# Summing the squares of an RMS norm: GpSimd adds before TensorE sums, one weight tile later

**Profiler page.** How to read it: one execution, slowest core, us unless ns; L and a number is a source line. 1 busy time by engine, 2 the same in 40 slices (tenths; PEclk the granted TensorE clock), 3 DMA queues, 4 the chain that set the end, 5 groups by cost and what they waited for, 6 DMA issues and landing times. The chain is left out here.

```text
span 1997.4 us, 36637 instructions
## 1 busy us (share of the span) xinstructions
PE 1880.0 (94%) x15694; PEld 1290.6 (65%) x15706; DVE 834.0 (42%) x1697; ACT 639.5 (32%) x1221; POOL 53.2 (3%) x58
## 2 busy tenths in 40 slices
PE   6899999999997998899999999989899999999996
PEld 6889998889996887744444434468775444444443
DVE  5767776767774566411111111145734111111112
ACT  4555555565554332211111111143313111111112
POOL 0500000500000000000000000000000000000000
PEclk9999999999999999999999999999999999999998
DMA  7245554245532335599999999633339999999992
GB/s 280 85 150 190 188 190 165 89 152 191 184 145 68 96 97 211 235 414 426 427 426 428 426 427 427 284 121 109 108 142 415 427 427 427 426 426 427 427 428 107
DMA packets 54139, 540.29 MB, mean 270 GB/s; under 512 B 8624, under 2 KB 9552, under 8 KB 16464
## 3 DMA queue, kind: packets, MB, share of 16 engines
q1 hardware_dynamic: 53968, 537.83, 67.1%
HBM read 536.76 MB, written 1.05 MB: 269 GB/s over the span
## 5 line engine op out<-in xcount | busy, mean ns | idle before, releaser
L2795 PE MATMUL experts_psG<-places_gu,experts_xc 128*64 128x512 f32 x1344 | 297.6, 593 | 8.5 <-DMA places_gu<-in_moe_up 8.5
L439 DVE TENSOR_TENSOR ring_low<-ring_raw,ring_high 128x1024 fp32r<-128x1024 f32 x180 | 222.5, 1247 | 100.8 <-ACT ring_high L433 100.7
L2795 PEld LDWEIGHTS experts_psG<-places_gu,experts_xc 128*64 128x64 f32 x1344 | 97.1, 137 | 201.8 <-issue 184.3
L568 PE MATMUL ffn_ps<-first_x_split,ring_high 128*128 128x512 f32 x616 | 220.6, 396 | 0.3
L2724 DVE SCALAR_TENSOR_TENSOR experts_yc_low<-experts_psD,experts_slot_gate,experts_yc_high 128x512 fp32r<-128x512 f32 x64 | 48.0, 751 | 388.1 <-ACT experts_yc_high L2759 388.1
L433 ACT ACTIVATE ring_high<-ring_raw 128x1024 fp32r<-128x1024 f32 x180 | 186.7, 1051 | 68.6 <-PE ffn_ps L570 30.9
L569 PE MATMUL ffn_ps<-first_x_split,ring_low 128*128 128x256 f32 x704 | 183.4, 281 | 0.0
L2714 DVE TENSOR_TENSOR experts_sig<-experts_sig,experts_psG 128x256 f32<-128x256 f32 x64 | 27.0, 421 | 360.1 <-ACT experts_sig L2747 360.1
L2795 PE MATMUL experts_psG<-weights_gu,experts_xc 128*64 128x512 f32 x704 | 158.1, 599 | 5.6 <-DMA weights_gu<-in_moe_up 5.6
L2747 ACT ACTIVATE experts_sig<-experts_psG 128x256 f32<-128x256 f32 x64 | 24.6, 384 | 414.6 <-PE experts_psG L2795 414.6
L569 PEld LDWEIGHTS ffn_ps<-first_x_split,ring_low 128*128 128x128 f32 x704 | 132.1, 188 | 7.1
(11 more groups left out here) (510 smaller groups left out, 3294.1 us busy)
## 6 DMA issues: line engine op xcount, KB each, us to landing
ring_raw<-in_w SPq DMA_DIRECT2D x90, 1024.0 KB, 4.8
places_gu<-in_moe_gate SPq DMA_DIRECT2D x42, 2048.0 KB, 28.3
places_gu<-in_moe_up SPq DMA_DIRECT2D x42, 2048.0 KB, 29.7
places_d<-in_moe_down SPq DMA_DIRECT2D x32, 2048.0 KB, 28.6
weights_gu<-in_moe_gate SPq DMA_DIRECT2D x22, 2048.0 KB, 27.1
weights_gu<-in_moe_up SPq DMA_DIRECT2D x22, 2048.0 KB, 28.6
weights_d<-in_moe_down SPq DMA_DIRECT2D x16, 2048.0 KB, 25.9
experts_d_more<-in_moe_down SPq DMA_DIRECT2D x16, 2048.0 KB, 27.9
```

The costliest lines, as they stand in the source:

```text
L439: dve.tensor_tensor(self.low[:, n % AHEAD], self.raw_half(n), self.high[:, n % AHEAD], ALU.subtract)\
L568: pe.matmul(out, w[0][:, kk], f.both[:, :, kk], start=kk == 0, stop=False)
L2795: ins = pe.matmul(out, xc[:, kk], wgu[gu[0]][:, kk, :, j * S:(j + 1) * S], start=kk == 0, stop=kk == DT - 1)
```

**Old kernel.**

- time, median of 3 runs: 1998.38 us (1994.6, 1998.38, 2000.84)
- span of the profiled execution: 1997.4 us; its time outside the profile is not listed by itself
- mean granted TensorE clock: 0.986
- PE busy: 1880.0 us (94%)
- DVE, ACT, POOL busy: 834.0, 639.5, 53.2 us
- stages by the first rounding of x on ACT: mix0 8.4, ffn0 122.3, mix1 314.1, ffn1 420.8 us

**Task.**

```python
h = rmsnorm(x, attn_norm[l])
proj = h @ w_in[l]
...
x = x + mixed @ w_o[l]
h2 = rmsnorm(x, ffn_norm[l])
gate, up = jnp.split(h2 @ w_gate_up[l], 2, axis=-1)
x = x + (jax.nn.silu(gate) * up) @ w_down[l]
```

```python
def rmsnorm(x, g):
    xf = x.astype(jnp.float32)
    y = xf * lax.rsqrt(jnp.mean(xf * xf, axis=-1, keepdims=True) + RMS_EPS)
    return (y * g.astype(jnp.float32)).astype(x.dtype)
```

**Patch.** The first block's norms get another way of summing. GpSimd adds the 8 tiles of squares down to 2 in three instructions over two tiles each: tiles 4 and 5 onto 0 and 1 when six squares are there, tiles 6 and 7 onto 2 and 3 when eight are, and then 2 and 3 onto 0 and 1. PE waits for all three and multiplies two tiles with the ones instead of eight. On PE the sum moves behind the second weight tile (`project(1)`, or `up` 0). On ScalarE the rounding of tile 4 moves in front of `scale`. The ffn stages get GpSimd instructions, which they did not have. There is one more semaphore per norm.

```diff
@@ class PreNorm
+        self.folded = st.sem("folded")
...
+    def fold(self, gp):
+
+        sq = self.f.sq
+        for i in range(2):
+            gp.wait_ge(self.squares, DT // 2 + 2 * i + 2)
+            gp.tensor_tensor(sq[:, 2 * i:2 * i + 2], sq[:, 2 * i:2 * i + 2], sq[:, 4 + 2 * i:6 + 2 * i], ALU.add)\
+                .then_inc(self.folded, 1)
+        gp.wait_ge(self.folded, 2)
+        gp.tensor_tensor(sq[:, 0:2], sq[:, 0:2], sq[:, 2:4], ALU.add).then_inc(self.folded, 1)
...
-        for t in range(DT):
-            pe.wait_ge(self.squares, t + 1)
-            ins = pe.matmul(self.bank[:, 0:S], self.k.c("ones"), self.f.sq[:, t], start=t == 0, stop=t == DT - 1)
+        pe.wait_ge(self.folded, 3)
+        for t in range(2):
+            ins = pe.matmul(self.bank[:, 0:S], self.k.c("ones"), self.f.sq[:, t], start=t == 0, stop=t == 1)
@@ stage_mix1, GpSimd
                 gp.memset(s8[:, :, 0:16], 0.0)
+                norm.fold(gp)
                 gp.wait_ge(evac, 5)
@@ stage_mix1, ScalarE
                     ring.round(act, base + AHEAD - 1)
+                ring.round(act, base + 4)
                 norm.scale(act)
-                for n in range(4, 9):
+                for n in range(5, 9):
@@ stage_mix1, TensorE
                 project(0)
+                project(1)
                 norm.sum(pe)
-                for n in range(1, 5):
+                for n in range(2, 5):
@@ stage_ffn1
+            @block.gpsimd
+            def _(gp):
+                norm.fold(gp)
...
                 ring.round(act, base + AHEAD - 1)
-                norm.scale(act)
...
                     if n < len(order) - 1:
                         ring.round(act, base + n + AHEAD)
+                    if n == 0:
+                        norm.scale(act)
...
-                    if n == 0:
+                    if n == 1:
                         norm.sum(pe)
```

**Predicted.** The prediction took TensorE, busy 94% of the span, as the bound. Matmuls and waits (-0.15 us) plus half clock (+3.3) gave +3.15 us on 1997.4, plus 1.0 to the runs' median: 2001.5 us, range 1995 to 2006.5.

**Effect.** About level: a run takes 0.32% more time than it did.

The changed kernel takes 2001.91 us (median of 20 runs, 1998.0 to 2007.07), the kernel before, on the same chips, 1996.87 us (20 runs). The ratio is 1.0032, 95% interval 1.0023 to 1.0041: slower by 5.0 us in the medians and 5.9 us in the means. That is about the 0.3% that the prediction took as its line between "slower" and "no change", and the interval holds the line. The forecast, 2001.5 us, came out almost exactly, but partly by luck: it stood on 1998.38 us, 1.5 us above what 20 runs gave later. The forecast difference was +3.15 us.

A forecast was written before the change was run, and what follows sets the result against it.

The forecast's parts named there:

- Six matmuls less: At each of the four norms PE saves six fp32 matmuls of 0.434 us: 2.6 us per norm, 10.4 us in all.
- The adds: GpSimd's three adds per norm: 1.28 us each when the port is free, bounds 1.04 and 2.16 us.
- mix0, gain 2.5 us and no wait: At mix0's start PE finds the folded data ready; tile 1 and the sum end at 24.4 instead of 26.97.
- margin of 0.6 us: In mix0 the folds were to be done 0.6 us before PE leaves its second weight tile.
- The waits of 3.2, 4.4 and 3.2 us: PE stands idle for GpSimd's third add after the second weight tile in ffn0, mix1 and ffn1.
- The sum of matmuls and waits, -0.15 us: Four norms together: -2.5 in mix0, +0.65 in ffn0, +1.05 in mix1, +0.65 in ffn1; bounds -4.8 to +4.55 us.
- Half clock behind the waits, +3.3 us: Clock halves after new PE waits: 1.7 us in mix1, one and a half at 1.1 in ffn; range 0 to 5.1.
- What a wait needs for a fall: Read from the earlier profile: between dense tiles a 2.2 us PE wait kept full clock, one of 2.8 did not.
- The rival that the half clock decides: Slower: half clock after each of three waits, up to +9.65 us, 2008.0 us; decided at +6 us; chance 0.18.
- Nothing but the waits: Rival: no half clock except in mix1, or hidden; +1.55 us or less, 1999.9 us; chance 0.2.
- The matmuls' time comes through: Rival: quick, unblocked folds let the saved matmul time show at every norm; -4.8 us, 1993.6 us; chance 0.12.

The follow-up runs named there:

- mix0 alone: The changed kernel with the new fold, sum and order kept only in mix0, the other stages as before; ratio 0.9973 to the kernel before, run again 0.9971.
- mix1 alone: The changed kernel with the new fold, sum and order kept only in mix1, the other stages as before; ratio 1.0006 to the kernel before.
- the filler: The changed kernel with unread matmuls before PE's wait for the folds, 6 per ffn stage, 9 in mix1, none in mix0; 1994.79 us, ratio 0.9992.
- the adds on VectorE: The changed kernel with the same three adds per norm on VectorE instead of GpSimd; 1989.67 us, ratio 0.9962 to the kernel before.
- one add less: The changed kernel with two GpSimd adds per norm instead of three, PE summing four tiles; 1992.32 us, ratio 0.9972 to the kernel before.
- the ffn stages alone: The changed kernel with the new fold, sum and order kept only in the two ffn stages; ratio 1.0001 to the kernel before, run again 0.9999.
- the change again: The changed kernel, unaltered, timed and profiled a second time; ratio 1.0026 to the kernel before.
- the move alone: The changed kernel without folds: PE sums eight tiles, still one weight tile later, ScalarE's rounding of tile 4 still early; 1995.34 us, ratio 0.9992.

**Why the prediction held, and where it was off.**

**Six matmuls less, 2.6 us per norm: right.** Four less gave 1.7 us per ffn stage, six less 2.4 with 0.28 us of wait.

**The adds.** 1.28 us for a free one: 1.26 to 1.30 measured. The estimate from the Trainium skill (GPSIMD Engine Reference, section 3.1), 1.12 us, was too low. The blocked third add in the ffn stages was forecast at 2.1 us and took 2.13.

**mix0, gain 2.5 us and no wait: right in three profiles of four.** In this profile of the change PEld waited 1.04 us. I called VectorE idle there from 18.78 on. It was the earlier trace rows, but the change lets ScalarE round tile 4 before the logarithm, as soon as PE has used tile 0, and VectorE's split of it started at 21.02, 0.04 us ahead of the third add. Both sides of that race hang on the clock: its first rise came at 18.9 us here and at 20.9 before (PE's weight loads go from 0.21 to 0.12 us apart), so PE was through its two tiles at 22.44 and not at the forecast 23.5, and tile 0 was free sooner. In mix0 alone (both profiles) and in the change's second profile the clock rose later, at 19.5 to 21.1, the third add came ahead of the split, and PE did not wait. From mix0 alone, again:

```profile
21.19 1.29 POOL L527 TENSOR_TENSOR first_sq<-first_sq 128x512 f32<-128x512 f32 x1
21.36 2.21 DVE L439 TENSOR_TENSOR ring_low<-ring_raw,ring_high 128x1024 fp32r<-128x1024 f32 x1 [2.88 <-ACT ring_high L433]
```

From the first matmul of the stage to the end of the sum and the second tile it is 24.24 - 14.98 = 9.26 us, before 26.97 - 15.43 = 11.54: a gain of 2.3 us, in which about 1 us from the earlier clock stands against the wait. The forecast's margin of 0.6 us was no margin against where the clock rises.

**The waits of 3.2, 4.4 and 3.2 us: right for the ffn stages, and for mix1 at full clock.** Measured on PEld 3.03, 3.06 and 3.04. In mix1 PE's own tiles ran partly at half clock in that execution (a fall at the stage's start, 315.9), which ate into the wait. With the change in mix1 alone, and no fall before it, the wait is 4.29 us; from the timeline of that kernel:

```profile
324.63 1.36 PEld L556 LDWEIGHTS mix_ps<-first_sq,const 128*128 128x128 f32 x4 [4.29 <-POOL first_sq L527]
```

**The sum of matmuls and waits, -0.15 us: right** by the clock split, -0.3 with 0.9 either way. The ffn stages were +0.4 each instead of +0.65.

**Half clock behind the waits, +3.3 us: the term that was mis-sized.** The cause was right, the price of a fall nearly so (1.58 measured, 1.7 taken). I counted one fall for sure in mix1, and one and a half in the two ffn stages at 1.1 us each, as though part of the slow stretch would lie in the wait. Both profiles of the change have all three falls, and the slow stretch starts between 0.2 us before and 1.3 us after PE is at work again, so each costs nearly its 1.6 us in full: 4.8 us in the three stages. The runs say 6.0 us for the clock of the whole kernel; the last 1.2 us lie within what the clock split can tell, or in falls elsewhere. One such place is the start of mix1, where both profiles of the change have a fall (315.9 and 313.7) and the profile before has none.

**What a wait needs for a fall: the reading did not hold.** The prediction read off that 2.2 us between dense tiles passed and 2.8 did not. It compared PE's rows; by these the new waits were 2.7 to 2.9 us, and 4.09 in mix1 alone. All eleven of that length, in five profiles, were followed by a fall. But the 2.20 us wait at the start of mix1, which passed before, has a fall within 1.2 us of its end in ten of the fourteen profiles of this document, and of the three waits of 1.87 to 1.95 us one fell. So the forecast stood on one execution of a thing that comes out either way.

**The rival that the half clock decides** was forecast to need adds of 2.16 us in all and three falls. The three falls came, the long adds only for the third. The result is on the line between it and the forecast. "Nothing but the waits" fell with the filler and with the three falls. "The matmuls' time comes through" held in mix0 alone; at the ffn stages it came true only with the adds on VectorE.

**The expectations that failed.** For one add less I named the cover of the second add by the first two matmuls, but charged 1 us of wait per ffn stage all the same (-0.75 expected, -1.7 measured). For the ffn stages alone I expected 1.002, from their stage lengths, and got 1.0001. For the mix0 part I expected the stage's -2.3 us and got -5 in both sets of runs; the rival view, that its runs gain more than its stage, was right, and the table puts the excess of 2.8 us down to the clock. The second expectation for the ffn stages, 1.0005 to 1.002, was too high as well (0.9999). For mix1 alone (1.0006) the interval holds the expected ratio, but the stage was 2.5 us longer than expected in the profile. For the change again (1.0026) it does too, but the parts do not add up to it, as its rival had it. The filler was faster than expected, the move alone did not show its 0.9 us in mix1.

**What to carry to other kernels.**

Before work is taken off the engine that sets the pace, ask when the replacement is ready, not how much engine time it saves: two thirds of the adds were free and worth four matmuls, the last one cost a wait for two. Here a wait of 2.7 us or more (PE's rows) between dense matmuls was paid twice in each of eleven cases, once as idle time and once as half clock behind it, 1.6 us for a fall; of shorter ones, 1.9 to 2.2 us, some were and some were not. So with dense work around it a helper engine paid only where PE hardly had to stop for it. Where two parts of a change do not add up, multiply each run's time by its mean granted clock first: it tells a loss of work from a loss of clock, though not where the clock was lost; that the clock records of a profile tell, for one execution.

**What the runs showed of the hardware.**

- Two waits of the same length, 1.87 us in PE's rows, between the same instructions with the same work round them: the clock fell behind one and not behind the other. A wait's length alone does not say whether it does: behind the 2.20 us wait at the start of mix1 it fell in ten profiles of fourteen.
- In some 1380 us of identical instructions the clock made 8.0 us of difference in PE's busy time (1292.49 to 1300.52 us), with 38.8 and 55.4 us at half clock.
- A third add that starts 0.04 us behind a 1.23 us split takes 2.31 us instead of 1.29: nearly the whole of both. Which of the two comes first in mix0 changed between executions of the same kernel, with the time at which the clock first rose (18.9 or 20.2 us).
- With a wait of 4.09 us (mix1 alone) the half clock lasted 6.8 us and began 1.0 us before the wait's end; with those of 2.7 to 2.9 us it lasted 3.4 us and began at most 0.2 us before their end.
